# A streaming encoder on eight cores: first loads in turns, memory keys of three layers in later steps, ten x buffers and nine weight buffers

### What does this kernel compute?

```python
def memory_kv(mem, mem_norm_g, w_mem_kv, mk_norm_g):
    mk, mv = jnp.split(rms_norm(mem, mem_norm_g) @ w_mem_kv, 2, axis=-1)
    mk = rms_norm(mk.reshape(B, N_MEM, MEM_HEADS, HEAD_DIM), mk_norm_g)
    return mk, mv.reshape(B, N_MEM, MEM_HEADS, HEAD_DIM)

def layer(x, mem_k, mem_v, cache_k, cache_v, conv_state, ...):
    u = rms_norm(x, attn_norm_g) @ w_in                  # 1024 -> 1792
    q, k, v, cb, cc, cx, mq = jnp.split(u, SPLIT_IDX, axis=-1)
    a = window_attention(norm(q), norm(k), v, sinks)     # 8 heads, 2 kv heads, window 128
    cy = cb * causal_conv(cc * cx, conv_state, conv_w)
    mo = memory_attention(norm(mq), mem_k, mem_v)        # 4 heads into 256 memory tokens
    mix = jnp.concatenate([rms_norm(a, ..), rms_norm(cy, ..), rms_norm(mo, ..)], axis=-1)
    h = x + mix @ w_out
    gate, up = jnp.split(rms_norm(h, ffn_norm_g) @ w_gate_up, 2, axis=-1)
    return h + (jax.nn.silu(gate) * up) @ w_down         # D_FF 2816
...
for l in range(4):
    mk_p, mv_p = memory_kv(mem_prompt, mem_norm_g[l], w_mem_kv[l], mk_norm_g[l])
    yp = layer(yp, mk_p, mv_p, ...)                      # prompt, 2048 tokens a stream
    ys = layer(ys, cache_mem_k[l], cache_mem_v[l], ...)  # samples, 64 tokens a stream
```

### Which lines change?

- The memory is loaded in four transfers into two x buffers, in place of a tile of its own. A gate, a read of a key that an earlier load writes, orders the first loads: the first weight tile waits for chunk 3 of group 0, the second for chunk 5, the other two of the head tiles for chunk 7; the memory waits for the second weight tile, and group 1's x for the third tile of the convolution.
- The memory keys and values of layer 0 are still made in front; those of layers 1 to 3 are made in the second step of the layer before. The scratch tiles come from the pools: a weight buffer (in layer 0 part of `act`) for the normalized memory, `rs` and `sqs` buffers for the rest.
- There are ten x buffers in place of nine, nine weight buffers in place of ten, and two `sqs` buffers in place of three. The key that kept `act` behind the memory work falls away.
- VectorE now also waits for its own earlier reads of a buffer before it writes it.
- The builder's model of transfers has one time for each queue, which share when both are busy, and other costs of an issue (only in the model; the order follows from it).

```diff
 GL = 46
 D_FF = 2816
 NJ = 22
-NW = 10
-NX = 9
+NW = 9
+NX = 10
 LEAN = 100.0
 EVAC = 200.0
 
...
         for k in writes:
             self._need(eng, self.lastw.get(k), need, False)
             for ev in self.readers.get(k, ()):
-                self._need(eng, ev, need, False)
+                self._need(eng, ev, need, eng == "dve")
         waits = []
         for sid, val in need.items():
             if self.waited[eng].get(sid, 0) < val:
...
             reads, writes = [solid(k) for k in op.subs[0][1]], [solid(k) for k in op.subs[0][2]]
             t = max(t, self.ready(eng, reads, writes))
             self.t[eng] = t + op.subs[0][4]
-            self.dma_t = max(self.dma_t, t + 1500.0) + nbytes / 330.0
-            vis = self.dma_t + 500.0
+            o = "sp" if eng == "pool" else "pool"
+            a = max(self.dma_t[eng], t + 1500.0)
+            need = nbytes / 310.0
+            both = min(2 * need, max(0.0, self.dma_t[o] - a))
+            self.dma_t[o] += both / 2
+            self.dma_t[eng] = a + need + both / 2
+            vis = self.dma_t[eng] + 500.0
             for k in writes:
                 self.wt[k] = (vis, "dma")
                 self.rt[k] = {}
...
 
     with ExitStack() as es:
         S = Sched(nc, es)
-        W = Weave(S, {"U": 4, "sq": 2, "sqs": 3, "sqh": 1, "rs": 4, "pT": 4, "den": 2, "stg": 2, "ptl": 2, "w": NW, "x": NX})
+        W = Weave(S, {"U": 4, "sq": 2, "sqs": 2, "sqh": 1, "rs": 4, "pT": 4, "den": 2, "stg": 2, "ptl": 2, "w": NW, "x": NX})
 
         def sb(name, shape, dt, st=es):
             return st.enter_context(nc.sbuf_tensor(name, shape, dt))
...
         yb = sb("yb", [128, 2, T], F32)
         psm = sb("psm", [128, 2, 4], F32)
         sq = [sb("sq%d" % i, [128, 2, T], F32) for i in range(2)]
-        sqs = [sb("sqs%d" % i, [128, T], BF16) for i in range(3)]
+        sqs = [sb("sqs%d" % i, [128, T], BF16) for i in range(2)]
         sqh = [sb("sqh0", [128, T], BF16)]
         rsb = [sb("rs%d" % i, [128, T], F32) for i in range(4)]
         pTb = [sb("pT%d" % i, [128, 2, 512], BF16) for i in range(4)]
...
         bd64 = sb("bd64", [128, 128], BF16)
         ones1 = sb("ones1", [128, 64], BF16)
         wb = [sb("w%d" % i, [128, 2048], BF16) for i in range(NW)]
-        with ExitStack() as tmp:
-            memT = sb("memT_sb", [128, 8, 256], F32, tmp)
-            memn = sb("memn", [128, 8, 256], BF16, tmp)
-            mrstd = sb("mrstd", [128, 256], F32, tmp)
-            mk_f = sb("mk_f", [128, 2, 256], F32, tmp)
-            mv_f = sb("mv_f", [128, 2, 256], F32, tmp)
-            msq = sb("msq", [128, 2, 256], BF16, tmp)
-            mrs = sb("mrs", [128, 2, 256], F32, tmp)
+        mrstd = sb("mrstd", [128, 256], F32)
         act = sb("act", [128, NJ, T], BF16)
 
         U = [es.enter_context(nc.psum_tensor("ps%d" % i, [128, 1024], F32)) for i in range(4)]
...
             return gtab[:, l * GL + j: l * GL + j + n]
 
         xv = [[V("x") for _ in range(4)] for _ in range(NG)]
-        for v in [v for vs in xv for v in vs]:
+        mv = [V("x") for _ in range(2)]
+        for v in [v for vs in xv + [mv] for v in vs]:
             v.refs = 1
 
         def xc(g, c, n=1):
...
 
         def xk(g, *cs):
             return [("x", xv[g][c // 2], c % 2, si) for c in cs for si in range(2)]
+
+        def mc(c, n=1):
+
+            v = mv[c // 4]
+            return lambda: xp[v.idx][:, c // 2 % 2, 256 * (c % 2):256 * (c % 2) + 256 * n]
+
+        def mk(c):
+            return [("x", mv[c // 4], c // 2 % 2, si) for si in range(2)]
 
 
 
...
             return Op("dve", [(lambda e: e.memset(real(out), 0.0), reads, writes, True, 30 + 1.045 * n, None)])
 
         def o_dma(q, out, in_, sem, nbytes, reads=(), writes=(), after=(), before=()):
-            return Op(q, [(None, list(reads), list(writes), False, 560.0 if q == "pool" else 60.0, None)],
+            return Op(q, [(None, list(reads), list(writes), False, 530.0 if q == "pool" else 450.0, None)],
                       dma=(out, in_, sem, nbytes), after=after, before=before)
 
         def soon(op, ns=EVAC):
...
         class Tiles:
 
 
-            def __init__(self, srcs, reads=()):
-                self.srcs, self.reads = srcs, reads
+            def __init__(self, srcs, gates=(), mark=None):
+                self.srcs, self.gates, self.mark = srcs, gates, mark
                 self.v = [V("w") for _ in srcs]
                 self.issued = self.used = 0
 
...
                     self.issued += 1
                     src, v = self.srcs[i], self.v[i]
                     w = src.shape[-1]
-                    yield o_dma("pool", lambda v=v, w=w: wb[v.idx][:, 0:w], src, ("ld_w%d", v), w * 512, reads=self.reads if i > 1 else (),
-                                writes=[("w", v)], before=["wq"])
+                    yield o_dma("pool", lambda v=v, w=w: wb[v.idx][:, 0:w], src, ("ld_w%d", v), w * 512,
+                                reads=self.gates[min(i, len(self.gates) - 1)] if self.gates else (),
+                                writes=[("w", v)] + ([(self.mark, i)] if self.mark else []), before=["wq"])
 
             def next(self, k):
 
...
         def qn(l, c, gj):
             return hnorm(l, uq[:, c, :], [("uq", c)], gj, [(0, T, uq[:, c, :], [("uq", c)])])
 
-        def s_heads(g, l, late=()):
-
-            tiles = Tiles([WA[l, t] for t in (0, 1, 2, 6)], late)
+        def s_heads(g, l, gates=(), mark=None):
+
+            tiles = Tiles([WA[l, t] for t in (0, 1, 2, 6)], gates, mark)
             yield from block_pair(tiles, to_uq(0), [("uq", 0)])
             for c in range(2):
                 yield from qn(l, c, 32)
...
             for c in range(4, 6):
                 yield from qn(l, c, 34)
 
-        def s_conv(g, l):
-
-            tiles = Tiles([WA[l, t] for t in (4, 5, 3)])
+        def s_conv(g, l, mark=None):
+
+            tiles = Tiles([WA[l, t] for t in (4, 5, 3)], (), mark)
             yield from block_pair(tiles, to_uq(6), [("uq", 6)])
 
             def to_p(oi, u):
...
                 yield from gemm_unit(uu, wv, wkey, 128, mx, "mx")
                 sgv = lambda s=s: halves(rsb[s.idx][:])
                 yield o_act(sgv, u2(ug, H), AF.Silu, T, [bk(ug, 0), bk(ug, 1)], [("rs", s)])
-                yield o_tt(halves(act[:, j, :]), u2(uu, H), sgv, ALU.mult, T, [bk(uu, 0), bk(uu, 1), ("rs", s)], [("act", j), "memreg"])
+                yield o_tt(halves(act[:, j, :]), u2(uu, H), sgv, ALU.mult, T, [bk(uu, 0), bk(uu, 1), ("rs", s)], [("act", j)])
 
         def s_down(g, l):
             tiles = Tiles([WD[l, h, c] for c in range(8) for h in range(2)])
...
                 if l == L - 1:
                     yield o_dma("sp", yT[g, 128 * c:128 * c + 128, :], xc(g, c), "st_y%d" % c, 294912, reads=xk(g, c))
 
-        def s_x(g):
+        def s_x(g, gate=()):
             for c in range(8):
                 yield o_dma("sp", xc(g, c), xT_in[g, 128 * c:128 * c + 128, :], ("ld_x%%d_%d" % (c % 2), xv[g][c // 2]), 294912,
-                            writes=xk(g, c))
+                            reads=gate, writes=xk(g, c))
 
         def cache_loads(g, l):
             for k, ap, src, n in (("kcT", kcT[:], kcT_in[l, g], 65536), ("vc", vc[:], vc_in[l, g], 65536),
...
                                   ("mvc", mvc[:], mvc_in[l, g].rearrange("(t p) f -> p t f", p=128), 262144)):
                 yield o_dma("pool", ap, src, "ld_" + k, n, writes=[k])
 
+        def s_memload(gate):
+            for i in range(4):
+                yield o_dma("sp", lambda i=i: mc(2 * i, 2)().rearrange("p (c t) -> p c t", c=2),
+                            memT_in[256 * i:256 * i + 256, :].rearrange("(c p) t -> p c t", p=128), "ld_mem%d" % i, 262144,
+                            reads=gate, writes=mk(2 * i))
+
         def s_memn():
 
-            m = "memreg"
             u = V("U")
             for i in range(4):
-                yield o_act(msq[:], memT[:, 2 * i:2 * i + 2, :], AF.Square, 512, ["memT", m], ["msq"])
-                yield o_pe([mm(ub(u, 0, 256), ones1024[:], msq[:, j, :], i == 0 and j == 0, i == 3 and j == 1, ["msq", "ones1024", m],
-                               bk(u, 0), 256, True) for j in range(2)])
-            yield o_act(mrstd[:], ub(u, 0, 256), AF.Ln, 256, [bk(u, 0), m], ["mrstd"], bias=EPS)
-            yield o_act(mrstd[:], mrstd[:], AF.Exp, 256, ["mrstd", m], ["mrstd"], scale=-0.5)
+                r = V("sqs")
+                yield o_act(lambda r=r: sqs[r.idx][:, 0:512], mc(2 * i, 2), AF.Square, 512, mk(2 * i), [("sqs", r)])
+                yield o_pe([mm(ub(u, 0, 256), ones1024[:], lambda r=r, j=j: sqs[r.idx][:, 256 * j:256 * j + 256], i == 0 and j == 0,
+                               i == 3 and j == 1, [("sqs", r), "ones1024"], bk(u, 0), 256, True) for j in range(2)])
+            yield o_act(mrstd[:], ub(u, 0, 256), AF.Ln, 256, [bk(u, 0)], ["mrstd"], bias=EPS)
+            yield o_act(mrstd[:], mrstd[:], AF.Exp, 256, ["mrstd"], ["mrstd"], scale=-0.5)
 
```

(73 more changed lines are left out.)

### What did one profiled run look like?

One profiled execution on the slowest core, in us unless ns is written; L12 is line 12 of the kernel. 1 busy time (PEld: TensorE's weight loads), 2 busy tenths in 40 slices (PEclk: granted clock), 3 DMA queues, 4 the chain that ended last, 5 costly groups with the idle time before them and its releaser, 6 DMA issues.

```text
span 3190.6 us, 64531 instructions; the slowest of 8 cores (3181.4 to 3190.6 us)
## 1 busy us (share of the span) xinstructions
PE 3081.1 (97%) x25368; PEld 2342.9 (73%) x25368; DVE 1318.9 (41%) x2366; ACT 1242.3 (39%) x1818; POOL 459.2 (14%) x860
## 2 busy tenths in 40 slices
PE   4699999999999999998998999999999999999999
PEld 2487877778787787875866778787777878778767
DVE  3643525244362534525334153452524435253331
ACT  4534425244442524433243153443515344252420
POOL 1011111111111111111111111111111111111110
PEclk9999999999999999999998999999999999999999
DMA  9596968878687886968968778696887969788775
GB/s 176 93 163 105 147 111 131 134 112 143 97 144 123 129 133 106 152 111 150 142 117 142 121 126 135 100 145 110 135 130 117 141 98 145 114 133 134 127 136 102
DMA packets 152983, 407.54 MB, mean 128 GB/s; under 512 B 29424, under 2 KB 42864, under 8 KB 152688
## 3 DMA queue, kind: packets, MB, share of 16 engines
q0 software_dynamic: 127360, 378.59, 75.6%
q1 hardware_dynamic: 25328, 24.82, 2.7%
HBM read 768.73 MB, written 14.20 MB: 245 GB/s over the span
## 4 chain that ended last, share of the span: by engine, by line
PE 92%; DMA 4%; DVE 1%; ACT 1%; issue 1%; SPq 1%; DVEq 0%; ACTq 0%; POOL 0%
PE ps L477 87%; PE ps L479 5%; DMA x<-xT 3%; DMA yT<-x 1%; SPq L111 1%; ACT sq L552 0%; DMA w<-WA 0%; ACT rs L486 0%; DVE xa L496 0%; DVE mx L496 0%; ACT pT L486 0%; DVE x L492 0%; DVE sqs L492 0%; ACT den L486 0%; DVE memn L496 0%
## 5 line engine op out<-in xcount | busy, mean ns | idle before, releaser
L477 PE MATMUL ps<-mx,w 128*128 128x288 bf16 x13312 | 1650.1, 286 | 4.9 <-DVE mx L496 4.9
L477 PEld LDWEIGHTS ps<-mx,w 128*128 128x128 bf16 x13312 | 1303.9, 98 | 337.1 <-issue 7.2
L486 ACT ACTIVATE rs<-ps 128x576 f32<-128x576 f32 x544 | 352.5, 651 | 1212.9 <-PE ps L477 1207.4
L477 PE MATMUL ps<-act,w 128*128 128x288 bf16 x5632 | 737.5, 287 | 0.0
L492 DVE TENSOR_TENSOR act<-ps,rs 128x576 bf16<-128x576 f32 x352 | 266.8, 758 | 1039.5 <-PE ps L477 1039.3
L477 PEld LDWEIGHTS ps<-act,w 128*128 128x128 bf16 x5632 | 534.8, 98 | 198.6 <-issue 67.5
L111 POOL DMA_DIRECT2D w<-WA x536 | 284.4, 531 | 1805.3 <-PE ps L477 1692.0
L477 PE MATMUL ps<-xa,w 128*128 128x288 bf16 x3328 | 457.1, 291 | 22.3 <-DVE xa L496 8.1
L477 PEld LDWEIGHTS ps<-xa,w 128*128 128x128 bf16 x3328 | 329.3, 99 | 116.8 <-issue 29.6
L492 DVE TENSOR_TENSOR x<-ps,x 128x288 f32<-128x288 f32 (+1 forms) x384 | 212.6, 554 | 260.7 <-PE ps L477 258.2
L552 ACT ACTIVATE sq<-x 128x1152 f32<-128x1152 f32 x128 | 147.1, 1162 | 369.9 <-DVE x L492 233.4
(11 more groups left out here) (99 smaller groups left out, 1263.5 us busy)
## 6 DMA issues: line engine op xcount, KB each, us to landing
w<-WA POOLq DMA_DIRECT2D x536, 512.0 KB, 7.7
w<-WD POOLq DMA_DIRECT2D x256, 352.0 KB, 4.6
x<-xT SPq DMA_DIRECT2D x32, 288.0 KB, 13.6
yT<-x SPq DMA_DIRECT2D x32, 288.0 KB, 7.0
mkcTs<-mkcT POOLq DMA_DIRECT2D x16, 128.0 KB, 6.6
mvcs<-mvc POOLq DMA_DIRECT2D x16, 128.0 KB, 6.8
memT_sb<-memT SPq DMA_DIRECT2D x1, 1024.0 KB, 17.9
o_mk<-mk_f SPq DMA_DIRECT2D x8, 128.0 KB, 5.1
```

Source lines behind the costliest of these rows:

```text
L477: fn = lambda e: e.matmul(real(out), real(lhsT), real(rhs), start=first, stop=last)
L486: fn = lambda e: e.activation(out=real(out), in_=real(in_), func=func, scale=scale, bias=bias)
```

### How long did it take before?

| | us |
|---|---|
| median of 3 runs | 3195.38 (3194.03 to 3197.51) |
| the profiled execution's own time | 3192.18 |
| its span (slowest core; the cores: 3181.4 to 3190.6) | 3190.6 |
| TensorE busy | 3081.1 (97%) |
| VectorE busy | 1318.9 (41%) |
| ScalarE busy | 1242.3 (39%) |
| GpSimd busy | 459.2 (14%) |

### What was predicted before the run?

The prediction took TensorE, busy for 97% of the span, to bound the kernel, with gains mostly from its idle time at the start. Its terms, -14 - 10 + 2 = -22 us, gave 3173 us, range 3156 to 3190.

### Did it help?

The edit saved 0.87% of the run time.

| | before, us | after, us |
|---|---|---|
| median | 3195.38 | 3167.33 (3165.86 to 3171.0, 4 runs) |
| ratio | 1 | 0.9913, 95% interval 0.9894 to 0.9933 |
| profiled execution, its span | 3192.18, 3190.6 | 3171.0, 3169.5 |
| TensorE busy | 3081.1 | 3081.1 |
| TensorE idle | 109.5 | 88.4 |

The kernel became 28 us faster (0.87%).

A forecast was written before the change was run, and what follows sets the result against it.

The forecast's parts named there:

- TensorE's idle time is what can be won: Whole span: TensorE is busy for 97% of it, so only its idle time, 109.5 us, can be gained.
- Most of that idle time lies at the start: First 143 us: TensorE idles 67.0 us there, of 109.5 us in the whole span.
- Turns, the gates that order the first loads, give back 14 us: Second stretch of the start: first x no longer shares its transfers; about 14 of 19.7 us idle come back.
- The later stretches of the start (72 to 143 us) give 10 us: Last two stretches, 25.6 us idle: three layers of memory keys leave, weights and x come in order; about 10 us go.
- Nine weight buffers and VectorE's own waits cost 2 us: No place named: fewer weight buffers and more own-engine waits of VectorE may cost 2 us.
- The strongest way to the other side: Front: gates delay weights and second x, idle stays near 67 us, fewer weight buffers add 10: 3205 us; slower 0.07.

### Why the time came out as forecast, and where the reasons failed

Forecast were 22 us less (3173 us), 14 and 10 us of them at the start and 2 us back for a weight buffer; 28 us came. That the two are close is luck: two errors offset each other, a gain of 24 us at the start of which 7.5 us came, and an exchange of groups that was not priced and gave 16.8 us. The main cause of the measured 28 us (3195.38 to 3167.33 us) is the tenth x buffer at the exchange of groups, and not the front of the program, from which the prediction took its whole gain. The kernel before with ten x buffers and nine weight buffers, all else as it was, took 0.9896 of its time (interval 0.9867 to 0.9924; the whole change took 0.9913, 0.9894 to 0.9933). The whole change with the tenth buffer withheld from groups 2 and 3 took 0.9970 (0.9959 to 0.9982), so that buffer is worth 18 us within the change.

**TensorE's idle time is what can be won: right.** Busy time was 3081.1 us on the slowest core of both kernels; idle time fell there from 109.5 to 88.4 us, and the spans differ by the same 21.1 us.

**Most of that idle time lies at the start, so the gain does too: wrong step.** The first 143 us held 67.0 us of idle time, but 29.9 us lay between 1000 and 1800 us, and the sum had no term for them: the tenth x buffer was not priced at all. With eight x buffers left for groups 2 and 3 TensorE idled 40.8 us in that stretch, with nine 29.9 and 28.4 us, with ten 13.2, 11.3, 10.9 and 3.8 us, each on the slowest core of one kernel. Over all cores these are 30.7 to 40.8 us, 22.2 to 29.9 us and 0.4 to 13.2 us. The mechanism is in SyncE's timeline. At the exchange a pair of chunks is stored (about 7 us), and only then can the new group's pair be loaded into its buffer (7 to 18 us); the new group's norm needs all four pairs. One spare buffer leaves three such turns, two spares leave two, and the last load is issued 33 us after the first store in place of 59 us. The share of DMA time in that stretch, 0.79 before and 0.81 after, shows nothing of it.

The Trainium skill, "Perfetto Trace Analysis", section "Optimization Strategy", says that the same gap repeating for a stretch on the engine that should be saturated can mean too little SBUF for the next tile, by buffer count. The counts above agree, though here the gap comes only at the two exchanges.

**Turns, the gates that order the first loads, give back 14 us of the second stretch (22 to 50 us): wrong.** Its idle time went from 19.7 to 18.2 us. The 14 us were taken from 34.7 us of waits for square sums, read as waits for the second group's x. But 19.9 us of them, the longest wait of 14.4 us included, were waits for the first group's x before 22 us; the second group's were 5.3 us twice, up to 51.8 us. Another 10.9 us in that stretch were waits for the memory's square sums, which the sum did not price. With the turns the first x did come sooner: the first square sums of it ran at 9.4 us in place of 14.4 us. But the next square sums in TensorE's fixed order were then the memory's, which the turns had put behind the second weight tile: issued at 22 us, with seven weight tiles issued from 14 us still under way, the memory made TensorE wait 11.4 us and then 4.2 us. One late transfer took the place of another. Without the turns the kernel took 0.9894 of the time before and idled 58.5 us to 200 us, against 59.6 us with them.

The Trainium skill, "DMA: Bandwidth & Descriptors", section "Issuing engines are not separate DMA queues", says that transfers of all issuing engines run on the same 16 DMA engines and interleave. The trace agrees: the memory's pieces of 256 KB on SyncE's queue took 21.5 us to land (median) beside the weights on GpSimd's, and the first group's pieces of 288 KB, issued before any weight tile, 7.2 us.

**The later stretches of the start (72 to 143 us) give 10 us, because three layers of memory keys leave: nearly right in size, the reason not shown.** Their idle time went from 25.6 to 17.6 us, but 50 to 72 and 143 to 200 us lost 2.8 and 1.4 us. Of 24 us forecast for the front, 7.5 came (67.1 to 59.6 us to 200 us). With the memory keys of all layers made in front again, in two kernels, the idle time to 200 us was 60.7 and 62.0 us as a mean over the cores, against 60.4 us after and 68.8 us before. So the move gives at most a small part of it, and the time of the second of them, 0.9936 against 0.9913, shows no difference beyond the intervals. The kernel before with ten x and nine weight buffers alone idled 64.8 us there; which part of the change gives the rest stays open.

**Nine weight buffers and VectorE's own waits cost 2 us: no sign of it.** In the kernel before with ten x and nine weight buffers TensorE idled 7.9 to 8.0 us from 1800 to 3100 us on every core, against 8.0 us with ten weight buffers. VectorE's own waits were not tried alone, nor were the two `sqs` buffers in place of three.

**The strongest way to the other side, transfers waiting for each other's landing (3205 us),** occurred with the memory's transfer (11.4 us of waiting) and stayed within the front, whose idle time still fell.

What stays open: within the whole change the tenth buffer is worth 18 us; in the kernel before, ten x and nine weight buffers gained 33 us. From 1000 to 1800 us TensorE idled 3.3 to 13.2 us over the cores of the kernel after and 0.4 to 3.9 us in the kernel before with ten, so the new order leaves some waits at the exchange. Without the turns it was 0.6 to 10.9 us; whether the builder's new model of transfers does the rest was not tried.

### What carries over to other kernels?

Before pricing a change, list every stretch in which the limiting engine idles, and give each part of the change a term there, also a buffer count that looks incidental. Where one group of data replaces another through a pool of buffers, count how many store-then-load turns the spares leave: the idle time of this kernel followed that number. An ordering of transfers helps an engine with a fixed order only as far as it brings the data in that engine's order; otherwise the wait passes to the next late transfer, as here from the second group's x to the memory (waits of 10.9 us before and 16.9 us after).

### What did the runs show of the hardware?

TensorE's clock differs within the start of one kernel. The same 24 matmuls took 3.10 us in one place of the kernel after and 5.65 us in another (timeline of TensorE):

```profile
51.97 3.10 PE L484 MATMUL ps<-xa,w 128*128 128x288 bf16 x24
...
84.24 0.64 PE L484 MATMUL ps<-sqs,ones 128*128 128x288 bf16 x2 [2.23 <-DVE sqs L499]
84.67 5.65 PE L484 MATMUL ps<-xa,w 128*128 128x288 bf16 x24
```

The granted clock was 1.00 in 51.97 to 55.07 us and 0.53 in 84.67 to 90.20 us, the first at the upper level (2.4 GHz), the second nearly all at the lower one (1.2 GHz); before it TensorE had waited 2.23 us and run two matmuls. So the stretch from 72 to 100 us shows 20.4 us busy with 106 matmuls after, at a granted clock of 0.76, and 19.9 us with 153 before, at 1.00: busy time there is no measure of work done, and differences of a few us in the idle time of the start may in part be the clock. The Trainium skill, "TensorE: Matmul & The Clock Gate", section "What's actually happening", names these two levels.

The waits at the exchange went along with a lower clock too: from 1500 to 1550 us the granted clock was 0.93 before and 1.00 after, from 1550 to 1800 us 0.96 and 0.99.
